# Low parts of seven weight chunks by accumulating DMA transfers in place of GpSimd subtractions

**Trace summary.** One profiled execution on the slowest core, in us unless ns is written; L12 is line 12 of the kernel. 1 busy time (PEld: TensorE's weight loads), 2 busy tenths in 40 slices (PEclk: granted clock), 3 DMA queues, 4 the chain that ended last, 5 costly groups with the idle time before them and its releaser, 6 DMA issues.

```text
span 735.8 us, 11350 instructions
## 1 busy us (share of the span) xinstructions
PE 718.9 (98%) x4596; PEld 647.3 (88%) x4596; DVE 441.7 (60%) x709; ACT 353.4 (48%) x462; POOL 64.6 (9%) x36
## 2 busy tenths in 40 slices
PE   7899999999999999999999999999999999998995
PEld 7899999988888788999999988889998888876884
DVE  4675565655467436755665655575552637795756
ACT  6644433453475545644333443476334524576451
POOL 0000000000000420000000000000006342140002
PEclk9999999999999999999999999999999999999998
DMA  8986544555436324655544556435554314543001
GB/s 278 364 315 244 193 175 171 178 201 192 172 130 268 118 102 185 229 183 197 191 172 171 180 210 241 172 143 202 197 192 178 143 58 125 179 155 114 1 1 57
DMA packets 20678, 128.36 MB, mean 174 GB/s; under 512 B 2432, under 2 KB 3328, under 8 KB 6432
## 3 DMA queue, kind: packets, MB, share of 16 engines
q1 hardware_dynamic: 20304, 127.54, 47.9%
q10 hardware_dynamic: 288, 0.16, 0.1%
q0 software_dynamic: 48, 0.13, 0.0%
HBM read 126.77 MB, written 1.05 MB: 174 GB/s over the span
## 4 chain that ended last, share of the span: by engine, by line
PE 95%; ACT 1%; DVE 1%; DMA 1%; issue 1%; SPq 0%
PE ps L366 29%; PE ps L368 29%; PE ps L367 29%; PE ps L557 1%; DMA raw<-in_gu 1%; PE ps L900 1%; PE ps L377 1%; PE ps L613 1%; PE ps L614 1%; PE ps L612 1%; PE ps L728 1%; ACT whi L972 1%; PE ps L432 0%; PE ps L882 0%; PE ps L603 0%
## 5 line engine op out<-in xcount | busy, mean ns | idle before, releaser
L366 PE MATMUL ps<-xth,whi 128*128 128x256 f32 x832 | 237.6, 286 | 5.4 <-DVE wlo L1496 2.9
L367 PE MATMUL ps<-xtl,whi 128*128 128x256 f32 x832 | 236.7, 285 | 0.0
L368 PE MATMUL ps<-xth,wlo 128*128 128x256 f32 x832 | 236.6, 284 | 0.0
L1360 DVE TENSOR_TENSOR wlo<-raw,whi 128x2048 fp32r<-128x2048 f32 x68 | 156.8, 2314 | 68.1 <-ACT whi L972 68.0
L972 ACT ACTIVATE whi<-raw 128x2048 fp32r<-128x2048 f32 x78 | 148.7, 1909 | 92.2 <-PE ps L368 89.6
L366 PEld LDWEIGHTS ps<-xth,whi 128*128 128x128 f32 x832 | 161.1, 194 | 6.2 <-DVE wlo L1360 2.7
L367 PEld LDWEIGHTS ps<-xtl,whi 128*128 128x128 f32 x832 | 161.2, 194 | 0.1
L368 PEld LDWEIGHTS ps<-xth,wlo 128*128 128x128 f32 x832 | 161.0, 193 | 0.0
L366 PE MATMUL ps<-whi,xth 128*128 128x512 f32 (+1 forms) x304 | 121.5, 400 | 0.8 <-ACT work L1265 0.7
L368 PE MATMUL ps<-whi,xtl 128*128 128x512 f32 (+1 forms) x304 | 117.1, 385 | 0.0
L367 PE MATMUL ps<-wlo,xth 128*128 128x512 f32 (+1 forms) x304 | 116.8, 384 | 0.0
(11 more groups left out here) (202 smaller groups left out, 667.1 us busy)
## 6 DMA issues: line engine op xcount, KB each, us to landing
raw<-in_gu SPq DMA_DIRECT2D x41, 1024.0 KB, 4.8
raw<-in_dn SPq DMA_DIRECT2D x22, 1024.0 KB, 4.7
raw<-in_win SPq DMA_DIRECT2D x8, 1024.0 KB, 4.8
raw<-in_fqk SPq DMA_DIRECT2D x8, 1024.0 KB, 4.9
raw<-in_wout SPq DMA_DIRECT2D x4, 1024.0 KB, 4.8
raw<-in_fg SPq DMA_DIRECT2D x4, 1024.0 KB, 4.8
raw<-in_fv SPq DMA_DIRECT2D x4, 1024.0 KB, 4.8
raw<-in_fo SPq DMA_DIRECT2D x4, 1024.0 KB, 4.8
```

Source lines behind the costliest of these rows:

```text
L366: pe.matmul(o, xh, wh, start=start, stop=False)
L367: pe.matmul(o, xh, wl, start=False, stop=False)
L368: return pe.matmul(o, xl, wh, start=False, stop=stop)
L1360: dve.tensor_tensor(wlo[:, c % RING, 0:n], raw[:, c % RING, 0:n], whi[:, c % RING, 0:n].bitcast(F32), ALU.subtract).then_inc(lo_ready, 1)
```

**Timings so far.**

| what | value |
|---|---|
| median of 3 runs | 738.09 us |
| the profiled execution | 737.6 us, span 735.8 us |
| TensorE matmul busy | 718.9 us, 98% of the span |
| VectorE busy | 441.7 us, 60% |
| ScalarE busy | 353.4 us, 48% |
| GpSimd busy | 64.6 us, 9% |
| 16 DMA engines | 47.9% busy with the main queue, 174 GB/s mean |
| granted TensorE clock, mean | 0.993 of full speed |

**Reference program.**

```python
def second_block(x, ...):
    for i in range(DEPTH_2):              # 2: _fox_mixer, then _dsa_mixer
        x = _layer_norm(DN_ALPHA * x + mixers[i % N_MIXERS](x), ln_g[i], ln_b[i], LN_EPS)
    return x

def _fox_mixer(x, w_in, b_f, w_out):
    q, k, v, f_logit, gate = _split(x @ w_in, [H * dh, H * dh, H * dh, H, D])
    ...                                   # causal softmax attention with forget gates
    return (jax.nn.silu(gate) * o.reshape(B, S, D)) @ w_out

def _dsa_mixer(x, cos_a, sin_a, cos_i, sin_i, w_in, kv_norm_g, w_uk, w_uv, w_out):
    q, ckv, kr, qi, ki, wi, gate = _split(x @ w_in, [H * dh, dc, dr, HI * di, di, HI, D])
    ...                                   # index scores, top-k, attention over the selected keys
```

**Change tried.** For the seven chunks from `C_FO` to `C_DQI + 1`, ScalarE writes the negated rounded weights to `wlo` with a second activation. GpSimd then issues a DMA that adds `raw` onto `wlo` inside SBUF. For each chunk but the last it announces `lo_ready` once the next chunk's transfer has been issued and this chunk's has landed, by a small memset into a scratch column. Two semaphores of the forget gate are merged into one, and the scratch tile `st` grows from 128 to 136 columns.

```diff
+REST_BY_DMA = list(range(C_FO, C_DQ))
...
+            def minus(c):
+
+                n = size[c]
+                act.activation(wlo[:, c % RING, 0:n], raw[:, c % RING, 0:n], ACT.Copy, scale=-1.0).then_inc(minus_ready, 1)
...
             hi(C_FV + RING)
+            minus(C_FO)
             hi(C_FV + 1 + RING)
             act.activation(v2[:, 0, 0:BANK], ps[:, 2, :], ACT.Copy, scale=rstd[:, 0:1]).then_inc(v2_act, 1)
+            minus(C_FO + 1)
             hi(C_FV + 2 + RING)
             exps(1, 0)
             exps(1, 1)
+            minus(C_FO + 2)
...
             load_table(ACT.Sqrt)
+            minus(C_FO + 3)
             hi(C_FO + RING)
             attn_hi(4, [6, 7], 4)
+            minus(C_DM)
             hi(C_FO + 1 + RING)
+            minus(C_DQI)
             ln_std(0, 0)
             hi(C_FO + 2 + RING)
             y_parts_hi(0)
+            minus(C_DQI + 1)
             hi(C_FO + 3 + RING)
             ln_std(0, 1)
             y_parts_hi(1)
...
-            for c in [C_WOUT + 1, C_WOUT + 2, C_WOUT + 3] + list(range(C_FO, C_DQ)):
+            for c in [C_WOUT + 1, C_WOUT + 2, C_WOUT + 3]:
                 lo(c)
+
+            n_rest = len(REST_BY_DMA)
+            for i, c in enumerate(REST_BY_DMA):
+                n = size[c]
+                pool.wait_ge(minus_ready, i + 1)
+                pool.dma_start(wlo[:, c % RING, 0:n], raw[:, c % RING, 0:n], accum_op=ALU.add).then_inc(rest_landed[i % 2], 16)
+                if i:
+                    pool.wait_ge(rest_landed[(i - 1) % 2], 16 * ((i - 1) // 2 + 1))
+                    pool.wait_ge(hi_ready, c)
+                    pool.memset(told[:, i - 1:i], 0.0).then_inc(lo_ready, 1)
+                else:
+                    pool.wait_ge(lo_ready, c)
+            pool.wait_ge(rest_landed[(n_rest - 1) % 2], 16 * ((n_rest - 1) // 2 + 1))
+            pool.wait_ge(hi_ready, REST_BY_DMA[-1] + 1)
+            pool.memset(told[:, n_rest - 1:n_rest], 0.0).then_inc(lo_ready, 1)
```

More of the change, by code:

```diff
@@ L123, in build @@
         sm = sb("sm", [P, SM_N])
-        st = sb("st", [P, 128])
+        st = sb("st", [P, 136])
         wf = sb("wf", [P, KD * 2 * H2])
@@ L148, in build @@
         cnt = st[:, 98:100]
-        zero, table, neg_mean = st[:, 120:121], st[:, 121:122], st[:, 122:123]
+        zero, table, neg_mean = (st[:, 120 + i:121 + i] for i in range(3))
+        told = st[:, 124:136]
         def view(mem, at, n, shape=None, /, **kw):
@@ L235, in build @@
         hi_ready, lo_ready, chunk_used = sem("hi_ready"), sem("lo_ready"), sem("chunk_used")
+        minus_ready, rest_landed = sem("minus_ready"), [sem(f"rest_landed{i}") for i in range(2)]
         wf_hi, wf_lo = sem("wf_hi"), sem("wf_lo")
@@ L253, in build @@
         y_psum_t, y_hi, y_lo = sem("y_psum_t"), sem("y_hi"), sem("y_lo")
-        f_psum, f_order, f_neg, f_exp, f_ln, f_log, cum_ready, cum_hi, cum_lo = (
-            sem(n) for n in ("f_psum", "f_order", "f_neg", "f_exp", "f_ln", "f_log", "cum_ready", "cum_hi", "cum_lo"))
+        f_psum, f_order, f_neg, f_soft, f_log, cum_ready, cum_hi, cum_lo = (
+            sem(n) for n in ("f_psum", "f_order", "f_neg", "f_soft", "f_log", "cum_ready", "cum_hi", "cum_lo"))
         hot_ready, diag_ready, row_psum, row_ready = sem("hot_ready"), sem("diag_ready"), sem("row_psum"), sem("row_ready")
@@ L1152, in _ @@
             act.wait_ge(f_neg, 1)
-            act.activation(fe, fa, ACT.Exp).then_inc(f_exp, 1)
-            act.wait_ge(f_exp, 1)
-            act.activation(fe, fe, ACT.Ln, bias=1.0).then_inc(f_ln, 1)
+            act.activation(fe, fa, ACT.Exp).then_inc(f_soft, 1)
+            act.wait_ge(f_soft, 1)
+            act.activation(fe, fe, ACT.Ln, bias=1.0).then_inc(f_soft, 1)
             load_table(ACT.Exp)
@@ L1609, in _ @@
             dve.wait_ge(f_order, 3)
-            dve.wait_ge(f_ln, 1)
+            dve.wait_ge(f_soft, 2)
             dve.tensor_tensor(fl, fe, fm, ALU.subtract).then_inc(f_log, 1)
```

**Effect.** Change in run time: +1.3%.

The changed kernel took 747.71 us (median of 4 runs, 745.43 to 750.57) against 738.31 us (median of 4, 737.51 to 739.55) for the kernel before: ratio 1.0128, 95% interval 1.0079 to 1.0177, 9.4 us slower. The profiled execution took 745.44 us with a span of 743.4 us, 7.6 us more than the span before.

A forecast was written before the change was run, and what follows sets the result against it. The prediction took TensorE, busy 98% of the span, to bound the kernel. It added 4.4 us of TensorE idle and about half a microsecond for late signal and roundings: 738.1 + 4.9 = 743.0 us, range 738.6 to 752.

The forecast's parts named there:

- nothing to gain: GpSimd: the seven removed subtractions of about 4.5 us each hold up nothing today, so removing them gains nothing.
- which chunks, and roughly when the last transfer leaves: Between the layers: only the two index query chunks are critical; the last one's transfer leaves near 615.4 us.
- the sum: TensorE's delay: 4.4 us idle, first wait included, plus perhaps half a microsecond; 738.1 + 4.9 = 743.0 us.
- the landing time of an accumulating transfer: 1 MB transfer inside SBUF that also reads its destination: estimated 7 us, half as much again as a load's 4.8.
- TensorE's idle time in front of the two chunks: Index query chunks: last low part ready near 622.5 against 618.1 needed, 4.4 us idle in all, first wait included.
- a risk priced at over 10 us: Transfers run at half the rate of a load and queue behind one another, costing over 10 us.
- the first of the two waits: First index query chunk: low part needed at 614.9, announced near 615.5 to 616, a wait of about 1 us.
- Its last term: Added to the 4.4 us of TensorE idle: perhaps half a microsecond for the late signal and delayed roundings.

**Why the prediction was right in direction and too small in size.**

**The main cause.** The change made the kernel 9.4 us slower (747.71 against 738.31 us, ratio 1.0128, interval 1.0079 to 1.0177) because the low part of the second index query chunk came too late: its transfer was issued at 612.81 us, was announced at 623.21, and TensorE stood idle for 5.37 us in front of it and then lost 2.1 us more at the lower clock. With that one chunk's low part back on a GpSimd subtraction, and the six other transfers kept, the kernel took 738.89 us against 736.42 us for the kernel before, ratio 1.0033 (1.0011 to 1.0055).

**Right: nothing to gain.** I said that the removed subtractions held up nothing, and that the transfers for the four chunks of the attention's output projection and for the small chunk had room. With only the four output projection chunks by transfer, and the other three subtracted by GpSimd at their old times, the ratio was 1.0009 (0.9989 to 1.0028). With the small chunk by transfer too, TensorE did not wait for its low part. In the changed kernel 25 us of work were gone from GpSimd and bought nothing: in the kernel before, TensorE had waited for none of it.

**Right: which chunks, and roughly when the last transfer leaves.** I expected waits for the two index query chunks alone. I placed the negated rounding of the second one behind the first tile's high parts, and the issue of its transfer at 615.4 us in the time of the kernel before. I took 613.26 us there for the start of this layer's products; it is the start of the second half of the small chunk's product, whose first matmul ran at 611.61, and nothing in the sum hung on that. The trace of the changed kernel shows the rounding where I placed it and TensorE waiting for the low parts of just these two chunks. The issue came 1.3 us after that second half began (612.81 against 611.49) where I had expected 2.1 us. The predicted range, 738.6 to 752 us, holds 747.71.

**Mis-sized: the landing time of an accumulating transfer.** I had put it at 7 us, half as much again as the 4.8 us of a plain load. The first transfer of the changed kernel, issued at 557.50 us with no load beside it, did take 6.9 us. The last took 10.4 us. With this length TensorE's idle time in front of the two chunks grew by 7.3 us (1.6 + 5.7) where I had 4.4: the landing took 3.4 us longer than I had put it, and an issue 0.8 us earlier took some of that back.

What the step left out is that the loads and the transfers pass through the same 16 engines, and that each slows the other. The engines were 97 to 99% busy from 598 to 623 us; by the trace, the transfers' packets held them for 65% of that stretch with 3.05 MB and the loads' for 33% with 3.42 MB. Over the whole kernel a megabyte held them for 5.3 us as a transfer and for 2.75 us as a load. With the third query chunk's load held back, the last transfer landed in 8.7 us and TensorE waited 3.7 us in place of 5.4. The loads of the first three query chunks took 9.1 to 10.0 us to land beside transfers, and the fourth, issued when the last transfer had landed, 4.9 us, as in the kernel before. The Trainium skill, "DMA: Bandwidth & Descriptors", section "SWDGE vs HWDGE vs iDMA", says that the transfers issued by GpSimd and the loads issued by SyncE feed different internal queues of an engine, between which it round-robins; both kinds slowing at once, 6.9 to 10.4 us and 4.9 to 9.3 us (the median of the four), agrees with that.

I had named, as a risk priced at over 10 us, that the transfers run at half the rate of a load and queue behind one another. The first half of it is what the packets show. As for the second, the two transfers issued 3.4 and 4.2 us before the preceding one had landed took 12.0 and 11.9 us, one issued after it had landed, with a load beside it too, 9.2 us, and the last was issued 1.5 us before the preceding one landed. What such an overlap costs by itself was not tried, so how the 3.4 us divide between loads and neighbouring transfers stays open.

**Near in size, wrong in reason: the first of the two waits.** I said that TensorE would wait about 1 us for the first index query chunk, because GpSimd announces a chunk only after it has issued the next transfer. The trace shows 1.60 us of delay, but GpSimd had issued the next transfer and then waited another 0.72 us for the transfer of this chunk itself, which took 12 us where I had counted on 7. With the second chunk's low part back on a GpSimd subtraction no later transfer held the announcement back, and the wait of 1.4 us stayed. That the number came out close was luck: the landing time, which I had too short, set it.

**Missing: the clock behind the idle time.** The sum had no term for it. Its last term was half a microsecond for a late signal and delayed roundings; the trace shows 0.15 us from the announcement to the matmul (623.21 to 623.36), and no row shows the rest. What did come on top was the clock. After 5.37 us of idle TensorE the granted clock was 0.60 of full speed from 623 to 629 us, much of it at the lower level of 1.2 GHz, and the products up to the second tile took 5.37 us where they took 3.30 before: 2.07 us. With 22 extra matmuls put into the idle time, the clock stayed at 1.00 and the same products took 3.32 us. So the idle time of TensorE brought the lower clock, and the second wait cost 5.7 + 2.1 = 7.8 us.

The terms then are 1.6 + 5.7 + 2.1 = 9.4 us where the prediction had 4.9 us. They are read in one pair of profiled executions, whose times are only 7.8 us apart (745.44 and 737.6 us) because the changed one had come to this stage 1.77 us earlier; that they add up to the 9.4 us between the medians is in part chance. The runs of the changed kernel fall at 745.4 (granted clock 0.993) and at 750 us (0.985), and extra work in the wait did not remove such a spread (742.39 to 748.79 us). The kernel before has it too: thirteen runs of it on another occasion went from 734.83 us (0.998) to 739.81 us (0.989). In the profile of the kernel with one load held back, the clock over the first 60 us was 0.91 against 1.00 in that of the changed kernel, and the first transfer was issued 3.5 us later (561.02 against 557.50), so at least part of the spread arises at the start, far from the change. How the rest arises was not tried.

**What to carry to other kernels.**

A transfer that replaces an engine's arithmetic has to be priced at the place where its result is taken, and with the loads that will run beside it: here it replaced 4.6 us of subtraction with a 1.9 us rounding and 10.4 us of landing, harmless for the chunks whose result was taken 11.7 us or more after the issue (the small one: issued at 598.09, used at 609.83), and costly for the two with less time than the landing took. Put such a transfer only where the result is needed late, and leave the short chains on an engine. Look at what the issuing engine does next, too: with the two index query chunks subtracted by GpSimd again and the small chunk still by transfer, GpSimd stood 7.6 us waiting for that transfer, its next subtraction slid onto VectorE's normalisation, and the kernel took 747.36 us against 736.42 us. And count the slower matmuls behind a wait of TensorE: they cost 2.1 us here on top of 5.4 us of idle time.

**What the runs showed of the hardware that I had not expected.**

While a GpSimd subtraction runs, a VectorE operation whose tensors all lie in SBUF waits until it has ended. This was seen with both index query chunks' low parts back on GpSimd subtractions and the five chunks ahead of them kept as transfers. The first of the two subtractions had slid from the time before the normalisation onto it; two VectorE operations took 5.05 and 4.87 us in place of 0.75 us, and the kernel took 747.36 against 736.42 us though no low part was late. In the kernel before, with only that subtraction moved some 5 us later, onto the normalisation, the operations took 5.15 and 4.79 us and the kernel 748.38 against 737.28 us, ratio 1.0154 (1.0117 to 1.019): about as much as the whole change had cost. The old order works because the normalisation falls between two subtractions (602.21 to 606.82 and from 610.37 us, with the VectorE operations from 607.23 to 610.29).

An operation that has one of its tensors in PSUM was not held up. In the kernel before it ran in the midst of a subtraction in 0.69 us:

```profile
602.21 4.61 POOL L1312 TENSOR_TENSOR wlo<-raw,whi 128x2048 fp32r<-128x2048 f32 x1 [2.60 <-ACT whi L972]
...
602.89 0.69 DVE L1389 SCALAR_TENSOR_TENSOR X<-X,ps 128x512 f32<-128x512 f32 x1 [4.25 <-PE ps L368]
```

The Trainium skill, "SBUF — State Buffer", section "SBUF: two separate sides", says that the pair of ports which the two engines share is an "exclusive lock", held for the whole instruction, when the VectorE operation has two SBUF inputs and the GpSimd operation reads SBUF. The 4.79 to 5.15 us, about one subtraction of 4.6 us each, agree with it.
